# All four decay groups before the values, and a later request for the second tile's x, in the opening of a hybrid decoder layer

**Trace summary.** The page is one execution under the profiler, slowest core; times in us unless marked ns, Lnnn a source line. Parts: engine busy times, 40 slices in busy tenths (PEclk is TensorE's granted clock), DMA queues, the critical chain, the costliest instruction groups (busy, mean ns, idle before and its releaser), DMA issues.

```text
span 1452.5 us, 25458 instructions; the slowest of 8 cores (1446.3 to 1452.5 us)
## 1 busy us (share of the span) xinstructions
PE 1420.3 (98%) x7858; PEld 669.8 (46%) x7858; DVE 805.1 (55%) x1230; ACT 664.3 (46%) x1204; POOL 608.2 (42%) x973
## 2 busy tenths in 40 slices
PE   4999999999999998999999999999999999999998
PEld 1545455455454544444444444444444444444443
DVE  3376665756557475536635645745644644654652
ACT  3886777776778574323313313413322323322322
POOL 3274554745546464425415414514424423422430
PEclk9999999999999999999999999999999999999999
DMA  9987666676755899660050061041033024013002
GB/s 193 192 145 179 139 172 143 156 158 131 181 127 150 165 195 176 208 193 15 1 174 30 1 159 44 2 131 58 15 95 95 15 62 128 15 59 102 30 1 87
DMA packets 126612, 156.96 MB, mean 108 GB/s; under 512 B 93712, under 2 KB 93840, under 8 KB 126480
## 3 DMA queue, kind: packets, MB, share of 16 engines
q1 hardware_dynamic: 117824, 124.40, 31.7%
q0 software_dynamic: 8656, 30.94, 12.5%
HBM read 124.90 MB, written 39.32 MB: 113 GB/s over the span
## 4 chain that ended last, share of the span: by engine, by line
PE 95%; DMA 3%; DVE 1%; issue 1%; POOL 0%; ACT 0%; SPq 0%; DVEq 0%; POOLq 0%; ACTq 0%
PE ps L742 41%; PE ps L752 21%; PE ps L621 15%; PE ps L731 7%; PE ps L652 4%; DMA xr<-x 2%; PE ps L703 1%; DMA wi<-w_in 1%; PE ps L713 1%; PE ps L642 1%; PE ps L631 1%; PE ps L673 1%; PE ps L692 0%; PE ps L685 0%; PE ps L662 0%
## 5 line engine op out<-in xcount | busy, mean ns | idle before, releaser
L742 PE MATMUL ps<-uT,wg 128*128 128x512 bf16 x1408 | 318.6, 380 | 3.9 <-DVE actT L1016 3.7
L742 PE MATMUL ps<-uT,wu 128*128 128x512 bf16 x1408 | 317.8, 379 | 0.0
L752 PE MATMUL ps<-wd,actT 128*128 128x512 bf16 x1408 | 306.5, 379 | 0.0
L621 PE MATMUL ps<-uT,wi 128*128 128x512 bf16 x1024 | 237.7, 382 | 0.9 <-DVE uT L921 0.9
L742 PEld LDWEIGHTS ps<-uT,wg 128*128 128x128 bf16 x1408 | 137.7, 98 | 170.2 <-issue 6.9
L752 PEld LDWEIGHTS ps<-wd,actT 128*128 128x128 bf16 x1408 | 137.7, 98 | 166.2
L742 PEld LDWEIGHTS ps<-uT,wu 128*128 128x128 bf16 x1408 | 137.4, 98 | 165.4 <-issue 0.7
L1139 POOL TENSOR_SCALAR R<-R,csts 128x512 f32<-128x512 f32 x176 | 164.2, 933 | 85.1 <-ACT R L894 84.3
L888 ACT ACTIVATE R<-ps 128x512 f32<-128x512 f32 x176 | 104.5, 593 | 205.8 <-DVE R L1006 143.4
L1016 DVE TENSOR_TENSOR actT<-ps,R 128x512 bf16<-128x512 f32 x176 | 120.2, 687 | 138.2 <-PE ps L742 102.7
L894 ACT ACTIVATE R<-R 128x512 f32<-128x512 f32 x176 | 109.2, 629 | 185.7 <-DVE R L1006 146.4
(11 more groups left out here) (119 smaller groups left out, 1526.8 us busy)
## 6 DMA issues: line engine op xcount, KB each, us to landing
xr<-x SPq DMA_DIRECT2D x34, 512.0 KB, 5.0
h_mid<-xr SPq DMA_DIRECT2D x32, 512.0 KB, 4.9
xa<-h_mid SPq DMA_DIRECT2D x32, 512.0 KB, 4.8
xr<-h_mid SPq DMA_DIRECT2D x32, 512.0 KB, 3.7
out<-xr SPq DMA_DIRECT2D x32, 512.0 KB, 2.7
xa<-x SPq DMA_DIRECT2D x30, 512.0 KB, 4.7
wi<-w_in POOLq DMA_DIRECT2D x11, 512.0 KB, 15.3
wg<-w_gate POOLq DMA_DIRECT2D x11, 512.0 KB, 18.2
```

What stands on the lines that cost most here:

```text
L621: ins = mm(ps[bank[piece][0]][:, 0:T], lhsT=wt[:, kc, m * P:(m + 1) * P], rhs=uT[t % 2][:, kc, :], start=(kc == 0), stop=(kc == KC - 1))
L742: ins = mm(ps[bank[piece][0]][:, 0:T], lhsT=wbt[w][:, kc, m * P:(m + 1) * P], rhs=vT[:, kc, :], start=(kc == 0), stop=(kc == KC - 1))
L752: ins = mm(ps[bank[piece][0]][:, 0:512], lhsT=actT[:, c, s * P:(s + 1) * P], rhs=wbt[w][:, c % 4, :], start=(c == 0), stop=(c == NFC - 1))
```

**Old kernel.**

- time, median of 3: 1454.24 us (1453.88 to 1454.51)
- profiled execution: 1454.03 us, span 1452.5 us on the slowest core (core 5)
- spans of the 8 cores: 1446.3 to 1452.5 us
- TensorE busy: 1420.3 us, 98% of the span
- VectorE, ScalarE, GpSimd busy: 55%, 46%, 42%
- chain that ended last: PE 95%, DMA 3%, DVE 1%, issue 1%
- mean granted TensorE clock, core 5: 0.995

**Reference program.**

```python
u = rmsnorm(h, norm_mix_w[l])
proj = u @ w_in[l]
hq, hf, hi, hg, att = jnp.split(proj, [...], axis=-1)
f = lb + (1.0 - lb) * jax.nn.sigmoid(hf)          # decays, from hf
log_f = jnp.log(f)
k_hg = 1.0 - f
q_hg = hq * HG_DK ** -0.5
v_hg = hi                                         # values
o_hg = hgrn2_chunkwise(q_hg, k_hg, v_hg, log_f)
...
h = h + mix @ w_out[l]
v = rmsnorm(h, norm_ffn_w[l])
gate = causal_depthwise_conv(v @ w_gate[l], conv_w[l], conv_b[l])
h = h + (jax.nn.silu(gate) * (v @ w_up[l])) @ w_down[l]
return rmsnorm(h, final_norm_w)
```

**Modification.** TensorE's order in the opening has `f2` and `f3` directly behind `f0` and `f1`. These two groups write the banks of the mixer's steps (`BANK_H1`, 5, for `f2`, and `BANK_O`, 7, for `f3`). The request for block 4 of x also waits for weight tile 1, and block 5 is asked for behind it.

```diff
 FIRST = {
     "pe": """
-T-4 T-3 T-2 T-1 f0 f1 v0 v1 q0 q1 f2 T0 T1 v2 f3 v3 j0 j1 j2 ak q2 j3 g0 g1 T2 g2 T3 g3 av q3
+T-4 T-3 T-2 T-1 f0 f1 f2 f3 v0 v1 q0 q1 T0 T1 v2 v3 j0 j1 j2 ak q2 j3 g0 g1 T2 g2 T3 g3 av q3
 """,
@@
     if kind in DENSE:
         end = {...}[kind]
+        if kind == "f" and key[0] == 0 and key[1] >= 2:
+            return [((BANK_H1, BANK_O)[key[1] - 2], (end,) + key)]
         if kind == "out" and key[0] == NST - 1:
@@
                     if n >= 4:
                         line.wait_ge(*ev("ubf", *norm_key(n - 2 if n >= 6 else n - 4)))
+                    if n == 4:
+                        line.wait_ge(s_wi[1], 16)
                     if k == 1:
                         line.wait_ge(*dma("hst", t, s))
```

**After the run.** Slower: a run takes 0.51% more time than it did.

| | before | after |
|---|---|---|
| time, median of 6 | 1454.36 us (1452.78 to 1454.76) | 1462.30 us; without the disturbed run 1461.85 us (1460.09 to 1462.88) |
| profiled execution | 1454.03 us, slowest core 1452.5 us | 1461.71 us, slowest core 1460.2 us |
| spans of the 8 cores | 1446.3 to 1452.5 us, median 1449.5 | 1445.4 to 1460.2 us, median 1456.6 |

One of the six runs after (1589.84 us) was disturbed on one half of the chip, and such runs are left out of every range and ratio in this text. The ratio is 1.0051, 95% interval 1.0039 to 1.0062: the change costs about 7.4 us where 3.8 us of gain were forecast. The spans have spread: two cores (1445.4 and 1446.6 us) are among the fastest of either kernel, the other six take 1453.7 to 1460.2 us.

A forecast was written before the change was run, and what follows sets the result against it. TensorE was taken to bound the kernel, busy 98% of the span. Gross gain 3.56 + 2.55 = 6.1 us, less 1.3 idle and 1.0 for ScalarE, nets 3.8 us: 1450.4 us, range 1448.2 to 1453.4.

The forecast's parts named there:

- a small help: In the opening, the later request for x leaves the moved decay groups' weights more of the DMA bandwidth; no separate size given.
- The idle of 4.20 us before the values is filled by the two decay groups: Opening, after 26.96 us: the other two groups' 16 matmuls take 3.56 us in the wait, finishing near 30.5 us.
- The clock stays at the upper level and the values take 3.56 us: Value matmuls after the wait: a pause of about 0.7 us should not lower the clock; 3.56 us instead of 6.11.
- The values' weights land near 31.1 us, as the DMA engines carry the same bytes until then: Second half of the value weights in the opening: landing time stays near 31.1 us, with the same bytes carried.
- The gain is carried to the end by a TensorE without gaps: From the opening to the kernel's end: gapless TensorE carries the net gain of 3.8 us through, giving 1450.4 us.
- The second tile's transposes cost about 1.3 us of idle: Second tile's transposes: the norm chain moves only to 40.1 us, TensorE is ready near 38.3; about 1.3 us lost.
- 1 us more for ScalarE's evictions and their banks: After the values: ScalarE must still evict in order and later groups' banks wait for it; 1 us off the gain.
- The strongest way to end slower, 1456.5 us, was late norms: Second tile: late x and two held banks delay norms and transposes, some 2 us net loss; slower had chance 0.08.

**Why the forecast was wrong.**

**The main cause.** The forecast was 1450.4 us, the kernel before takes 1454.4 and the change 1462.3 (ratio 1.0051). The change made two DMA transfers meet that had just missed each other: the transposes of the second recurrent head's keys, in the hardware queue that SyncE feeds, and the packets of weight tile 2, in GpSimd's software queue. Before, the transposes began 1.8 to 3.3 us ahead of tile 2's first packet, took 1.5 to 2.0 us and were over 0.3 to 1.6 us before it; after, the two begin together on six of eight cores. There single packets of the weights last 4.2 to 6.0 us, the transposes take 8.3 to 10.0 us, tile 2 lands at 62.8 to 66.0 us, where it had landed at 55.3 to 58.4 us, and TensorE idles 8.3 to 9.7 us before the first gate group. On the slowest core its clock falls in that idle, so that the next 16 matmuls take 6.18 us instead of about 3.6. On the two other cores at most one of the 512 transpose packets was left when tile 2 began; nothing is held up there, and their spans are 1445.4 and 1446.6 us. Moving those transposes ahead of 1 MB of x, with the whole change in place, brought the ratio from 1.0051 down to 1.0015; moving them behind 512 KB in the kernel before, without the change, brought it to 1.0042. That is the cause shown from both sides. Over all core profiles of the eight kernels run, 12 had at least 386 of the 512 packets left when tile 2 began, and all 12 were held up, with a packet of over 3.5 us; 42 had at most 2 left, and none was.

**What made them meet.** It was the later request for x, which the forecast treated as a small help. Alone it gave 1.0061, and the new order alone 1.0009 (0.9989 to 1.0028). The request leaves the DMA engines at a share of 0.73 between 10 and 15 us, where it had been 1.06, and 0.51 MB have to be moved later. Transfers far behind come later for it: weight tile 10, the last ahead of tile 2, by 3 us with the request alone, the transposes by 2 us. The request for tile 2 stands behind GpSimd's arithmetic of the third decay group and doesn't move back with them; with the later x alone it even goes out 1.3 us earlier (47.7 us against 49.0, medians). The new order takes a second piece off the margin from the other side (from the first transpose packet to tile 2's, 3.1 us before and 1.2 us with the order alone), and its runs are mixed for it: five of eight at 1452.2 to 1453.5 us, three at 1458.5 to 1461.6 us.

Step by step:

- *The idle of 4.20 us before the values is filled by the two decay groups.* Right. On the slowest core the values start at 30.13 us with no idle before them; on other cores at most 1.57 us is left of it.
- *The clock stays at the upper level and the values take 3.56 us.* Right: 3.61 us on the slowest core, and on core 5 a granted clock of 1.00 in both windows where it had been 0.94 and 0.50.
- *The values' weights land near 31.1 us, as the DMA engines carry the same bytes until then.* The time was nearly right, 28.5 to 30.0 us, but the reason was wrong. The bytes were not the same: the engines carried one block less by 15 us, and that both blocks of x had been put behind them is what brought the tiles in early (with the order alone they land at 29.1 to 32.0 us). The sum ended at the values and never asked who stands behind in that line.
- *The gain is carried to the end by a TensorE without gaps.* This is the step that failed, together with the one above: new waits for transfers stood at nothing in the sum, without a reason. The runs show one of 8.3 to 9.7 us for weight tile 2 on six of eight cores in its place.
- *The second tile's transposes cost about 1.3 us of idle.* The right size: 0.7 to 3.2 us, median 1.8. The forecast's own two times, 40.1 us for the norms and 38.3 us for TensorE, also leave 1.8 us; it took 1.3 without saying why. With the order alone it was 1.5 us on every core. The later x probably gives the difference: its second block is at times not there when ScalarE wants it (0.71 us of wait on the slowest core).
- *1 us more for ScalarE's evictions and their banks.* For ScalarE this was near: it holds TensorE up by 0.9 us once. As the last term of the sum it was far too small, since the next limit was the weights: TensorE, now ahead, met tiles that hadn't landed. With the order alone, where no profiled core has a packet held up, TensorE waits 0.9 to 2.3 us for the value weights and 0.5 to 2.8 us for tile 2, and the opening (from the first decay matmul to the attention's values) shrinks by 1.2 us and not by 3.8.
- *The strongest way to end slower, 1456.5 us, was late norms.* The sign was right and the mechanism wrong. The wait for the norms is 1.8 us, hardly more than the 1.5 us with the order alone; what cost the time began some 12 us further on, in DMA traffic that the change doesn't mention.

What should have warned was in the trace before: a DMA share of 0.96 or more in every window from 10 to 56 us. With the DMA engines this full, taking a request out of a slot that no other transfer used was a cost here, whatever TensorE did.

What stays open: why a transpose and a software queue's packets hold each other up for microseconds, and why, of ten cores with a short overlap (32 to 112 packets left), four were held up and six not. About 2 us of the loss remain without the meeting (1.0015, interval 1.0004 to 1.0026). There tile 2 lands at 57.3 to 59.8 us and TensorE waits 1.8 to 3.8 us for it, a wait that the kernel before doesn't have. That the unused DMA time at 10 to 15 us is behind it is my explanation, which was argued and not isolated. Some 2 us also remain where weight tiles 2 and 3 are asked for so late that they can't meet the transposes (1.0037 with the change, 1.0021 without it, with overlapping intervals).

**What to carry to other kernels.**

When the DMA engines are full, draw the line of transfers past the place that you change and ask which pairs came close to each other before; a margin of a microsecond or two in the trace is a condition of the kernel, and one that no semaphore guards. Look at GB/s beside the DMA share in the idle time: a late weight at 30 GB/s isn't waiting its turn, something holds it. And split a change that has two edits before believing in either: here the small edit alone cost as much as both together.

**What the hardware showed that I had not expected.**

- A DMA transpose between SBUF tiles and a casting load from the software queue can hold each other up far beyond their bytes: 128 KB of transposes took 8.3 to 10.0 us instead of 1.5 to 2.0. The weights' packets (4096 bytes, 0.32 us in the median) then lasted up to 5.95 us; those of the second head's transposes (256 bytes, 0.018 us) lasted at most 2.58 us but started at 17 to 30 per us on the slowest core, where 433 had started in one us before. Others were held up with them: the longest packet of all, 7.20 us, was in a queue that carries instructions.
- It isn't the overlap of the two queues as such. After the change the first head's transposes ran beside the last packets of weight tile 10; on core 0 they took 3.5 us (46.48 to 49.95), and the longest packet of any kind there, one of x, took 1.99 us. What differs is not settled.
- A sixteenth of a transpose can lag. In the kernel before, on five of the eight cores, 33 or 34 of the 512 packets of the second head's transposes came 0.7 to 1.1 us after the rest, as if one of sixteen engines were behind. With these transposes behind 512 KB more of x, six of eight cores had 32 to 44 packets left when tile 2 began. The page "DMA: Bandwidth & Descriptors" of the Trainium skill notes, in "Latency and other measured facts", that two of the DMA engines (7 and 15) are usually slower in traces, and offers the software queue's descriptor rings as a best guess at the cause. It ties this to the software queue, while these packets are in the hardware queue, and the records here don't name the engine of a packet, so no run here shows that it is the same.
